# Up stages: nine of eleven gated-product tiles turned by transposing DMAs in place of TensorE

## The chip, the cores and the metric

One core of one Trainium2 chip runs the whole program. The metric is the device time in microseconds (us) of one execution; several executions give a median. Profiles are of one execution. TensorE is called PE, VectorE DVE, ScalarE ACT, GpSimd POOL and SyncE SP, as in the profile.

## The reference

One layer of an encoder on 256 tokens of width 2048: a gated feed-forward block, a mixing block and a second gated feed-forward block, each between two RMS norms. The change lies in the two feed-forward blocks:

```python
def swiglu(h, w_gate, w_up, w_down):
    return (jax.nn.silu(h @ w_gate) * (h @ w_up)) @ w_down

h = swiglu(rmsnorm(x, ffn1_pre_g[l]), ffn1_w_gate[l], ffn1_w_up[l], ffn1_w_down[l])
x = x + 0.5 * rmsnorm(h, ffn1_post_g[l])
```

with `w_gate` and `w_up` 2048x5632 and `w_down` 5632x2048, all float32. The gated product `silu(h @ w_gate) * (h @ w_up)` is 256x5632.

## The kernel before

Every float32 operand is split into a high part in a rounded format (`hi`, an ACT copy) and the remainder (`lo`, a DVE subtraction), and each product is made of three matmuls, hi*hi, hi*lo and lo*hi, each 128 rows by 512 columns.

An **up stage** (`f` = 0 and 1, one for each feed-forward block) computes the gated product in eleven tiles `j` = 0 to 10 of 512 columns. Tile 0 (`first_tile`) is plain. In tiles 1 to 10 half of the contraction is plain, in eight half-steps `half(b, j, 0)` to `half(b, j, 7)` (weights in the ring `raw`, split to `whi` and `wlo`, 12 matmuls each), and half goes through four groups `products(f, j, 0)` to `products(f, j, 3)` of seven products of sums of weight blocks (a Strassen-like scheme with 7 products for 8; 21 matmuls each). Their weights lie in two areas, `srawA` and `srawB`, used in turn; group 0 of a tile always uses B. Each area is loaded by two DMAs of 512 KB (`sums` on SP, lines 309 and 311); ACT copies the blocks (`block_hi`, L505) and the sums (`sum_hi`, L516); DVE makes the sums (L915 to L918) and the remainders (L932, L939). For group 0 of tiles 2 to 10 the sums are made by POOL (L430 to L433) instead.

At the end of a tile's group 3 the partial products in the PSUM banks 4 to 7 are added into banks 0 to 3 by eight DVE additions (`combine`, L1079), which begin when ACT has copied bank 4 to `U` (L659). Then ACT takes the silu of banks 0 and 1 into the tile `nat` (`silu`, L601), and DVE multiplies it by banks 2 and 3 (`gated`, L1068). `nat` then holds 2 x 128 tokens by 512 columns. It must be turned (tokens to the free side) to be the stationary operand of the down stage: PE does that one tile later, in `hidden(f, j - 1)` between `half(b, j, 6)` and `half(b, j, 7)`, with eight 128x128 transposes (L1663) into banks 4 and 5, and ACT copies these to `hT` (`hidden_out`, L563, two copies). `hT` is split to `hT_hi` and `hT_lo` only at the end of the stage.

The order in each engine is written out by hand, and every engine works in order. PE in tile `j` (2 to 10):

```python
half 0, products 0, half 1, half 2, products 1, half 3, half 4, products 2,
half 5, products 3, half 6, hidden(f, j - 1), half 7
```

`products(f, j + 1, 0)` waits for `h_ok` of the first half of tile `j` (`gated`'s first instruction), besides the remainders of its weights. SP issues each load when the buffer that it overwrites has been used: `half(j + 1, 0)` when PE has done `half 4` of tile `j`, `sums(j + 1, 0)` when PE has done two and four of the seven products of group 2, `half(j + 1, 1)` when it has done `half 5`, `sums(j + 1, 1)` in group 3. ACT's order around that point is `block_hi(f, j + 1, 0)`, the copy to `U`, `hi` of `half(j + 1, 1)`, `sum_hi(f, j + 1, 0)`, `silu(b, j)`, `hidden_out(f, j - 1)`. DVE's is `combine(f, j)`, `lo` of `half(j + 1, 1)`, `block_lo(f, j + 1, 0)`, `sum_lo(f, j + 1, 0)`, `gated(b, j)`.

Of the kernel before, what the change touches and what calls it, by code (L numbers as in the profile page):

```python
# [55 lines left out]
RORDER = (6, 4, 2, 3, 0, 1, 7, 5)  # L56
HORDER = (0, 1, 4, 2, 5, 6, 3, 7, 8, 9, 10)
HPLACE = {5: 4, 8: 5, 11: 6, 14: 3, 16: 7, 19: 8, 23: 9, 27: 10}
NS = len(PAIRS)
UP = 16 + 2 * PLAIN * (FTILES - 1)  # L60
NQ = NS * (FTILES - 1)
# [59 lines left out]
def build(nc, x_d, g1pre_d, w1g_d, w1u_d, w1d_d, g1post_d, mixpre_d, win_d, lb_d, gnorm_d,  # L121
          wpool_d, psc_d, wout_d, mixpost_d, g2pre_d, w2g_d, w2u_d, w2d_d, g2post_d, out_d):
    f32 = mybir.dt.float32
    f32r = mybir.dt.float32r
    i32 = mybir.dt.int32
    ACT = mybir.ActivationFunctionType
    AX = mybir.AxisListType
# [10 lines left out]
    wlo2 = at("wlo2", 72, [P, 2, 1024], f32r)  # L138
    whi2 = at("whi2", 80, [P, 2, 1024], f32r)
    hT = at("hT", 64, [P, FC, SEQ])  # L140
    hT_lo = at("hT_lo", 64, [P, FC, SEQ], f32r)
    hT_hi = at("hT_hi", 108, [P, FC, SEQ], f32r)
    sraw = [at("srawA", 16, [P, 7, NT]), at("srawB", 108, [P, 7, NT])]
# [65 lines left out]
    with ExitStack() as ctx:  # L209
# [20 lines left out]
        vcol_tr, vcol_ok = sem("vcol_tr"), sem("vcol_ok")  # L230
        silu_ok, h_ok = sem("silu_ok"), sem("h_ok")
        h_tr, h_hi, h_lo = sem("h_tr"), sem("h_hi"), sem("h_lo")
        y_done, y_free, y_sq = sem("y_done"), sem("y_free"), sem("y_sq")

        ms_ok, r_ok = sem("ms_ok"), sem("r_ok")
# [42 lines left out]
        def _(sp):  # L278
# [9 lines left out]
            def up(b, w):  # L288
                f = 0 if b == U1 else 1
                rows = [m[0].rearrange("(c p) f -> p c f", p=P) for m in w]  # L290

                def part(m, pair, j):
                    return rows[m][:, 2 * pair:2 * pair + 2, j * NT:(j + 1) * NT]

                def half(j, h):
                    i, m = half_of(j, h)
                    load(b + 16 + 2 * PLAIN * (j - 1) + h, part(m, NS + i, j))

                def sums(j, s):
                    q = NS * (j - 1) + s  # L300
                    a = area(q)
                    early = (3, 7) if s == 1 else (2, 4)
                    for m, col, products in ((0, B11, early[0]), (1, T1, early[1])):
                        if q >= 2:
                            sp.wait_ge(p_done, 7 * (NQ * f + q - 2) + products)
                        elif q == 1:
                            sp.wait_ge(w_used, b + 12)
                        if col == B11:
                            sp.dma_start(sraw[a][:, B11:B11 + 2, :], part(0, PAIRS[s], j)).then_inc(s_in[a], 16)
                        else:  # L310
                            sp.dma_start(sraw[a][:, T1:T1 + 2, :], part(1, PAIRS[s], j)).then_inc(s_in[a], 16)

                for h in range(16):
                    if not f and h in (1, 2, 6, 8):
                        load_x({1: 1, 2: 2, 6: 3, 8: 4}[h])
                    load(b + h, part(h % 2, h // 2, 0))
                    if h == (11 if f else 9):
                        sums(1, 0)
                half(1, 0)
                half(1, 1)  # L320
                sums(1, 1)
                half(1, 2)
                half(1, 3)
                for j in range(1, FTILES):
                    half(j, 4)
                    sums(j, 2)
                    half(j, 5)
                    half(j, 6)
                    sums(j, 3)
                    half(j, 7)  # L330
                    if j < FTILES - 1:
                        half(j + 1, 0)
                        sums(j + 1, 0)
                        half(j + 1, 1)
                        sums(j + 1, 1)
                        half(j + 1, 2)
                        half(j + 1, 3)
# [151 lines left out]
        def _(act):  # L489
# [58 lines left out]
            def unit_hi(step, g0, u):  # L548
# [7 lines left out]
                                               ACT.Copy, scale=vcol[:, g0 + k:g0 + k + 1])  # L556
                ins.then_inc(u_hi, 1)

            def hidden_out(f, j):

                for c in range(2):
                    act.wait_ge(h_tr, 2 * (FTILES * f + j) + 1 + c)
                    nc.scalar.activation(flat(hT[:, 4 * j + 2 * c:4 * j + 2 * c + 2, :]), ps[4 + c][:],  # L563
                                         ACT.Copy).then_inc(h_ev, 1)

# [27 lines left out]
            def silu(b, j):  # L593
                f, k = (0, 0) if b == U1 else (1, 4)
                act.wait_ge(w_used, b + 16 + 2 * PLAIN * j - 1)
                if j == 0:
                    act.wait_ge(r_ok, 7 if f else 1)
                else:
                    act.wait_ge(h_tr, 2 * (FTILES * f + j))
                for t in range(TOK):  # L600
                    nc.scalar.activation(nat[:, t, :], ps[t][:], ACT.Silu,  # L601
                                         scale=rr[:, k, t:t + 1]).then_inc(silu_ok, 1)
# [33 lines left out]
            def up_tile(b, j):  # L636

                f = 0 if b == U1 else 1
                pp = (FTILES - 1) * f + j - 1
                if j == 1:  # L640
                    silu(b, 0)
                block_hi(f, j, 1)
                half_hi(b, j, 2)
                sum_hi(f, j, 1)
                half_hi(b, j, 3)
                block_hi(f, j, 2)
                half_hi(b, j, 4)
                sum_hi(f, j, 2)
                half_hi(b, j, 5)
                half_hi(b, j, 6)  # L650
                block_hi(f, j, 3)
                sum_hi(f, j, 3)
                half_hi(b, j, 7)
                hi(b + 16 + 2 * PLAIN * j)
                if j < FTILES - 1:
                    block_hi(f, j + 1, 0)
                act.wait_ge(p_done, 7 * (NQ * f + NS * j - 1) + 1)
                act.wait_ge(post_ok, 8 * pp)
                nc.scalar.activation(U[0][:], ps[4][:], ACT.Copy).then_inc(p1_ok, 1)  # L659
                hi(b + 16 + 2 * PLAIN * j + 1)  # L660
                if j < FTILES - 1:
                    sum_hi(f, j + 1, 0)
                else:
                    hidden_hi(f, 0)
                silu(b, j)
                hidden_out(f, j - 1)
                if j == FTILES - 1:
                    d = b + UP
                    hidden_hi(f, 1)
                    hi(d + 2)  # L670
                    hi(d + 3)
                    hi(d + 4)
# [814 lines left out]
        def _(pe):  # L1487
# [193 lines left out]

            def hidden(f, j):
                pe.wait_ge(h_ok, 2 * (FTILES * f + j + 1))
                if j:
                    pe.wait_ge(h_ev, 2 * (FTILES * f + j))
                transpose_tile(nat, 0, (4, 5), h_tr, True)

# [45 lines left out]
            def products(f, j, s):  # L1733
# [4 lines left out]
                    pe.wait_ge(sprep_ok, 2 * f + 2)  # L1738
                if s == 0:
                    pe.wait_ge(h_ok, 2 * (FTILES * f + j - 1) + 1)  # L1740
                    if j >= 2:
                        pe.wait_ge(h_ev, 2 * (FTILES * f + j - 1))
                for n in (1, 6, 2, 7, 5, 4, 3) if s == NS - 1 else (1, 2, 5, 3, 6, 7, 4):
                    product(n, q, s == 0 and n in (1, 3, 5, 6, 7)).then_inc(p_done, 1)

# [19 lines left out]
            def up(b):  # L1765
                f = 0 if b == U1 else 1
                first_tile(b)
                for j in range(1, FTILES):
# [12 lines left out]
                    half(b, j, 5)  # L1781
                    products(f, j, 3)
                    half(b, j, 6)
                    pe.wait_ge(post_ok, 8 * ((FTILES - 1) * f + j - 1) + 6)
                    hidden(f, j - 1)
                    half(b, j, 7)

            def second_pair(d, b):
# [211 lines left out]
```

## Time and profile before

| | us |
|---|---|
| median of 3 runs | 1763.24 (1762.8 to 1765.05) |
| profiled execution, its own time | 1763.91 |
| its span | 1762.2 |
| PE busy | 1750.7 (99%) |
| DVE busy | 1454.3 (83%) |
| ACT busy | 962.3 (55%) |
| POOL busy | 148.6 (8%) |
| eight tile periods of the first up stage, group 0 of tile 2 to group 0 of tile 10 | 333.84 |
| the same of the second up stage | 334.71 |

Busy time is the union of an engine's instructions. Successive matmuls of PE overlap, and the ends of matmuls are modelled, so that PE looks busy even across a wait of some tenths of a us: what a PE instruction costs, and where PE waits, is read from the distance of one start to the next. The timeline gives start, duration, engine and line; in brackets stands the idle time of that engine before the instruction and what ended it. `SPq` rows are SP's issues of DMAs.

### The profile page before, as it was taken

How to read it: one execution, taken by the hardware profiler on the slowest of the kernel's cores; microseconds unless marked ns; L12 is line 12 of the kernel's file. 1: busy time of each engine (PE TensorE's matmuls, PEld its weight loads, DVE VectorE, ACT ScalarE, POOL GpSimd, SP SyncE). 2: the span in 40 equal slices, each digit the busy share in tenths (PEclk: the TensorE clock that was granted, in tenths of full speed). 3: DMA queues.
4: the chain of work that ended last, by engine and by line, in shares of the span. 5: the costliest groups of instructions: out<-in, count | busy, mean ns of one | idle time of the engine just before them, and what ended most of it. 6: DMA issues, size and time to landing. Idle time of an engine off the chain costs nothing.

```text
span 1762.2 us, 20077 instructions
## 1 busy us (share of the span) xinstructions
PE 1750.7 (99%) x7988; PEld 1451.3 (82%) x7988; DVE 1454.3 (83%) x1437; ACT 962.3 (55%) x1028; POOL 148.6 (8%) x186
## 2 busy tenths in 40 slices
PE   9999999999999999999999999999999999999998
PEld 7888888888888888888888888888888888888886
DVE  6999999999988767766856558999999999887666
ACT  5655565555555445745444447555555555564543
POOL 0011111111000000260001000111111111000000
PEclk9999999999999999999999999999999999999999
DMA  8566666666566566665554655666666666565664
GB/s 287 182 203 202 202 202 199 198 207 208 180 204 202 197 199 202 217 184 174 162 149 151 206 184 184 196 202 204 206 199 201 200 200 210 182 201 194 202 202 154
DMA packets 155773, 345.36 MB, mean 196 GB/s; under 512 B 10568, under 2 KB 11152, under 8 KB 155296
## 3 DMA queue, kind: packets, MB, share of 16 engines
q1 hardware_dynamic: 154832, 339.79, 61.4%
q0 software_dynamic: 736, 4.26, 0.6%
q8 instruction: 63, 1.03, 0.2%
q14 instruction: 30, 0.25, 0.0%
q10 hardware_dynamic: 112, 0.03, 0.0%
HBM read 341.94 MB, written 2.10 MB: 195 GB/s over the span
## 4 chain that ended last, share of the span: by engine, by line
PE 96%; DVE 1%; DMA 1%; ACT 1%; issue 1%; DVEq 0%; POOLq 0%; POOL 0%; ACTq 0%
PE ps L1493 22%; PE ps L1495 22%; PE ps L1494 22%; PE ps L1728 7%; PE ps L1730 7%; PE ps L1729 7%; PE ps L1802 2%; PE ps L1805 2%; PE ps L1804 2%; PE ps L1663 1%; PE ps L1905 1%; DMA raw<-in_ffn_w_down_dram 0%; PE ps L1589 0%; PE ps L1512 0%; DMA srawB<-in_ffn_w_up_dram 0%
## 5 line engine op out<-in xcount | busy, mean ns | idle before, releaser
L899 DVE TENSOR_TENSOR wlo<-raw,whi 128x1024 fp32r<-128x1024 f32 x440 | 540.9, 1248 | 152.5 <-ACT whi L495 151.4
L495 ACT ACTIVATE whi<-raw 128x1024 fp32r<-128x1024 f32 x440 | 456.6, 1056 | 269.2 <-DMA raw<-in_ffn_w_down_dram 155.1
L1493 PE MATMUL ps<-whi,xT_hi 128*128 128x512 f32 x1080 | 426.2, 395 | 0.1
L1495 PE MATMUL ps<-whi,xT_lo 128*128 128x512 f32 x1080 | 420.9, 390 | 0.0
L1494 PE MATMUL ps<-wlo,xT_hi 128*128 128x512 f32 x1080 | 420.5, 389 | 0.0
L1493 PE MATMUL ps<-whi,hT_hi 128*128 128x512 f32 x672 | 262.2, 390 | 0.0
L1495 PE MATMUL ps<-whi,hT_lo 128*128 128x512 f32 x672 | 261.5, 389 | 0.0
L1494 PE MATMUL ps<-wlo,hT_hi 128*128 128x512 f32 x672 | 261.4, 389 | 0.0
L1493 PEld LDWEIGHTS ps<-whi,xT_hi 128*128 128x128 f32 x1080 | 202.8, 188 | 43.4 <-issue 1.0
L1495 PEld LDWEIGHTS ps<-whi,xT_lo 128*128 128x128 f32 x1080 | 202.7, 188 | 42.9
L1494 PEld LDWEIGHTS ps<-wlo,xT_hi 128*128 128x128 f32 x1080 | 202.9, 188 | 40.1
L1493 PEld LDWEIGHTS ps<-whi,hT_hi 128*128 128x128 f32 x672 | 126.1, 188 | 26.6 <-DVE wlo L899 0.6
L1495 PEld LDWEIGHTS ps<-whi,hT_lo 128*128 128x128 f32 x672 | 126.1, 188 | 26.2
L1494 PEld LDWEIGHTS ps<-wlo,hT_hi 128*128 128x128 f32 x672 | 126.1, 188 | 26.1
L516 ACT ACTIVATE shiA<-srawA 128x2048 fp32r<-128x2048 f32 x40 | 76.9, 1922 | 100.5 <-DVE srawA L918 100.5
L516 ACT ACTIVATE shiB<-srawB 128x2048 fp32r<-128x2048 f32 x40 | 76.8, 1921 | 79.1 <-POOL srawB L433 52.1
L505 ACT ACTIVATE shiB<-srawB 128x1536 fp32r<-128x1536 f32 x40 | 59.6, 1491 | 90.6 <-DMA srawB<-in_ffn_w_up_dram 90.6
L939 DVE TENSOR_TENSOR sloA<-srawA,shiA 128x2048 fp32r<-128x2048 f32 x40 | 91.5, 2288 | 3.9 <-ACT shiA L516 3.9
L939 DVE TENSOR_TENSOR sloB<-srawB,shiB 128x2048 fp32r<-128x2048 f32 x40 | 91.3, 2282 | 0.0
L505 ACT ACTIVATE shiA<-srawA 128x1536 fp32r<-128x1536 f32 x40 | 59.9, 1499 | 44.4 <-DMA srawA<-in_ffn_w_up_dram 44.3
L1079 DVE TENSOR_TENSOR U<-ps,U 128x512 f32<-128x512 f32 x80 | 53.1, 684 | 36.0 <-ACT U L659 31.1
L430 POOL TENSOR_TENSOR srawB<-srawB 128x512 f32<-128x512 f32 x18 | 23.3, 1293 | 657.7 <-ACT U L659 657.7
(220 smaller groups left out, 2526.1 us busy)
## 6 DMA issues: line engine op xcount, KB each, us to landing
raw<-in_ffn_w_down_dram SPq DMA_DIRECT2D x136, 512.0 KB, 3.8
raw<-in_ffn_w_gate_dram SPq DMA_DIRECT2D x96, 512.0 KB, 3.7
raw<-in_ffn_w_up_dram SPq DMA_DIRECT2D x96, 512.0 KB, 3.7
raw<-in_w_in_dram SPq DMA_DIRECT2D x80, 512.0 KB, 3.6
srawB<-in_ffn_w_gate_dram SPq DMA_DIRECT2D x40, 512.0 KB, 4.7
srawB<-in_ffn_w_up_dram SPq DMA_DIRECT2D x40, 512.0 KB, 4.9
srawA<-in_ffn_w_gate_dram SPq DMA_DIRECT2D x40, 512.0 KB, 4.5
srawA<-in_ffn_w_up_dram SPq DMA_DIRECT2D x40, 512.0 KB, 4.6
```

The source lines that it names most:

```text
L495: nc.scalar.activation(hi_of(g), raw_of(g), ACT.Copy).then_inc(hi_ready, 1)
L505: nc.scalar.activation(flat(shi[a][:, B22:B21 + 1, :]), flat(sraw[a][:, B22:B21 + 1, :]), ACT.Copy).then_inc(s_hi, 1)
L516: nc.scalar.activation(flat(shi[a][:, T2:T1 + 1, :]), flat(sraw[a][:, T2:T1 + 1, :]), ACT.Copy).then_inc(s_hi, 1)
L899: V.tensor_tensor(lo_of(g), raw_of(g), hi_of(g).bitcast(f32), ALU.subtract).then_inc(lo_ready, 1)
L939: V.tensor_tensor(flat(slo[a][:, T2:T1 + 1, :]), flat(sraw[a][:, T2:T1 + 1, :]), flat(shi[a][:, T2:T1 + 1, :]).bitcast(f32), ALU.subtract) ...
L1079: V.tensor_tensor(out[:], a[:], b[:], ALU.add).then_inc(post_ok, 1)
L1493: mm(bank, a_hi, w_hi, start=start, stop=False, skip_group_check=skip)
L1494: mm(bank, a_hi, w_lo, start=False, stop=False, skip_group_check=skip)
L1495: return mm(bank, a_lo, w_hi, start=False, stop=stop, skip_group_check=skip)
L1728: mm(ps[bank][:], l_hi, shi[a][:, col, :], start=start, stop=False, skip_group_check=True)
L1729: mm(ps[bank][:], l_hi, slo[a][:, col, :], start=False, stop=False, skip_group_check=True)
L1730: return mm(ps[bank][:], l_lo, shi[a][:, col, :], start=False, stop=q % NS == NS - 1, skip_group_check=True)
```

## The change

For tiles 0 to 8 of both up stages (`XBAR` = 9) PE's turning and ACT's copy out of PSUM go. In their place ACT copies each token half of `nat`, read as 16-bit numbers, to `h_parts`, all low (or high) halves of the words first and then the others (`hidden_parts`, two copies of 1024 elements); SP issues two transposing DMAs of 256 KB from `h_parts` to `h_turned` (`turn`, after `sums(j + 1, 0)` and ahead of `half(j + 1, 1)`), and one tile later ACT puts the halves together into `hT` (`hidden_joined`, two copies of 1024 elements). Tiles 9 and 10 are turned by PE as before, since the two new buffers lie where these tiles' `hT` will stand. The waits follow: `silu` no longer waits for the transposes, and group 0 of a tile no longer for `hT`'s copies.

```diff
...
 HPLACE = {5: 4, 8: 5, 11: 6, 14: 3, 16: 7, 19: 8, 23: 9, 27: 10}
+XBAR = FTILES - 2
 NS = len(PAIRS)
...
     f32r = mybir.dt.float32r
+    u16 = mybir.dt.uint16
     i32 = mybir.dt.int32
...
     hT = at("hT", 64, [P, FC, SEQ])
+    h_parts = at("h_parts", 104, [P, TOK, 2 * NT], u16)
+    h_turned = at("h_turned", 100, [P, 8, SEQ], u16)
     hT_lo = at("hT_lo", 64, [P, FC, SEQ], f32r)
...
         h_tr, h_hi, h_lo = sem("h_tr"), sem("h_hi"), sem("h_lo")
+        h_parted, h_turn = sem("h_parted"), sem("h_turn")
         y_done, y_free, y_sq = sem("y_done"), sem("y_free"), sem("y_sq")
...
                             sp.dma_start(sraw[a][:, T1:T1 + 2, :], part(1, PAIRS[s], j)).then_inc(s_in[a], 16)
+
+                def turn(j):
+
+                    n = XBAR * f + j
+                    if n:
+                        sp.wait_ge(h_ev, 2 * (FTILES * f + j))
+                    for t in range(TOK):
+                        sp.wait_ge(h_parted, 2 * n + t + 1)
+                        sp.dma_start(h_turned[:, :, t * P:(t + 1) * P], h_parts[:, t, :],
+                                     transpose=True).then_inc(h_turn, 16)
 
...
                         sums(j + 1, 0)
+                        turn(j - 1)
                         half(j + 1, 1)
...
 
+            def hidden_parts(f, j, t):
+
+                n = XBAR * f + j
+                act.wait_ge(h_ok, 2 * (FTILES * f + j) + t + 1)
+                if n:
+                    act.wait_ge(h_turn, 32 * n)
+                nc.scalar.activation(h_parts[:, t, :].rearrange("p (two n) -> p two n", two=2),
+                                     nat[:, t, :].bitcast(u16).rearrange("p (n two) -> p two n", two=2),
+                                     ACT.Copy).then_inc(h_parted, 1)
+
+            def hidden_joined(f, j, c):
+
+                act.wait_ge(h_turn, 32 * (XBAR * f + j + 1))
+                nc.scalar.activation(
+                    hT[:, 4 * j + 2 * c:4 * j + 2 * c + 2, :].bitcast(u16).rearrange("p k (n two) -> p two k n", two=2),
+                    h_turned[:].rearrange("p (two k) n -> p two k n", two=2)[:, :, 2 * c:2 * c + 2, :],
+                    ACT.Copy).then_inc(h_ev, 1)
+
             def hidden_out(f, j):
...
                 for c in range(2):
-                    act.wait_ge(h_tr, 2 * (FTILES * f + j) + 1 + c)
+                    act.wait_ge(h_tr, 2 * (2 * f + j - XBAR) + 1 + c)
                     nc.scalar.activation(flat(hT[:, 4 * j + 2 * c:4 * j + 2 * c + 2, :]), ps[4 + c][:],
...
                     act.wait_ge(r_ok, 7 if f else 1)
-                else:
-                    act.wait_ge(h_tr, 2 * (FTILES * f + j))
+                elif j > XBAR:
+                    act.wait_ge(h_tr, 2 * (2 * f + j - XBAR))
                 for t in range(TOK):
...
                 half_hi(b, j, 2)
+                if j >= 2:
+                    hidden_joined(f, j - 2, 0)
                 sum_hi(f, j, 1)
...
                 half_hi(b, j, 4)
+                if j >= 2:
+                    hidden_joined(f, j - 2, 1)
                 sum_hi(f, j, 2)
...
                 half_hi(b, j, 6)
+                if j <= XBAR:
+                    hidden_parts(f, j - 1, 0)
                 block_hi(f, j, 3)
+                if j <= XBAR:
+                    hidden_parts(f, j - 1, 1)
                 sum_hi(f, j, 3)
...
                 silu(b, j)
-                hidden_out(f, j - 1)
+                if j > XBAR:
+                    hidden_out(f, j - 1)
                 if j == FTILES - 1:
...
                 pe.wait_ge(h_ok, 2 * (FTILES * f + j + 1))
-                if j:
+                if j > XBAR:
                     pe.wait_ge(h_ev, 2 * (FTILES * f + j))
...
                     pe.wait_ge(h_ok, 2 * (FTILES * f + j - 1) + 1)
-                    if j >= 2:
-                        pe.wait_ge(h_ev, 2 * (FTILES * f + j - 1))
                 for n in (1, 6, 2, 7, 5, 4, 3) if s == NS - 1 else (1, 2, 5, 3, 6, 7, 4):
...
                     half(b, j, 6)
-                    pe.wait_ge(post_ok, 8 * ((FTILES - 1) * f + j - 1) + 6)
-                    hidden(f, j - 1)
+                    if j > XBAR:
+                        pe.wait_ge(post_ok, 8 * ((FTILES - 1) * f + j - 1) + 6)
+                        hidden(f, j - 1)
                     half(b, j, 7)
...
```

## Rows read from the trace of the kernel before

**Rows 1.** The page, part 1: an engine's busy time, share and instructions.
```profile
PE 1750.7 (99%) x7988; PEld 1451.3 (82%) x7988; DVE 1454.3 (83%) x1437; ACT 962.3 (55%) x1028; POOL 148.6 (8%) x186
```

**Rows 2.** Timeline of PE around one turning, first up stage: start, duration, line.
```profile
93.19 0.39 PE L1495 MATMUL ps<-whi,xT_lo 128*128 128x512 f32 x1
93.42 1.03 PE L1663 MATMUL ps<-ident,nat 128*128 128x128 f32 x8
94.21 0.47 PE L1493 MATMUL ps<-whi,xT_hi 128*128 128x512 f32 x1
94.52 0.39 PE L1494 MATMUL ps<-wlo,xT_hi 128*128 128x512 f32 x1
```

**Rows 3.** Busy time by windows: length; busy and count by engine; granted clock; DMA.
```profile
99.78:433.62 333.84, 333.84 (x1505) 276.59 (x1504) 313.83 (x281) 190.65 (x169) 41.43 (x32) 1.00 0.66 202
1146.22:1480.93 334.71, 334.64 (x1506) 276.51 (x1504) 314.30 (x281) 190.80 (x169) 41.40 (x32) 1.00 0.66 201
...
252.50:254.00 1.50, 1.50 (x9) 1.23 (x7) 0.90 (x1) 1.28 (x1) 0.00 (x0) 1.00 0.00 0
```

**Rows 4.** Timeline of SP, one tile: second load of area B, then half 1.
```profile
248.30 0.37 SPq L311 DMA_DIRECT2D srawB<-in_ffn_w_up_dram  x1
253.06 0.37 SPq L286 DMA_DIRECT2D raw<-in_ffn_w_up_dram  x1
```

**Rows 5.** Timeline of ACT, the same tile.
```profile
236.90 1.92 ACT L516 ACTIVATE shiB<-srawB 128x2048 fp32r<-128x2048 f32 x1 [1.79 <-DVE srawB L918]
...
243.12 1.49 ACT L505 ACTIVATE shiA<-srawA 128x1536 fp32r<-128x1536 f32 x1 [2.41 <-DMA srawA<-in_ffn_w_up_dram]
246.88 1.92 ACT L516 ACTIVATE shiA<-srawA 128x2048 fp32r<-128x2048 f32 x1 [2.27 <-DVE srawA L918]
...
252.72 1.49 ACT L505 ACTIVATE shiB<-srawB 128x1536 fp32r<-128x1536 f32 x1 [2.02 <-DMA srawB<-in_ffn_w_up_dram]
...
256.69 1.06 ACT L495 ACTIVATE whi<-raw 128x1024 fp32r<-128x1024 f32 x1 [2.00 <-DMA raw<-in_ffn_w_up_dram]
```

**Rows 6.** Timeline of DVE, the same tile, from `combine` to `gated`.
```profile
254.72 0.69 DVE L1079 TENSOR_TENSOR U<-ps,U 128x512 f32<-128x512 f32 x1 [1.32 <-ACT U L659]
...
259.55 1.79 DVE L899 TENSOR_TENSOR wlo<-raw,whi 128x1024 fp32r<-128x1024 f32 x1
...
262.92 2.28 DVE L939 TENSOR_TENSOR sloB<-srawB,shiB 128x2048 fp32r<-128x2048 f32 x1
...
265.13 1.40 DVE L1068 SCALAR_TENSOR_TENSOR nat<-ps,rr,nat 128x512 f32<-128x512 f32 x2
```

**Rows 7.** Timeline of DVE: first addition of `combine`, three of eighteen tiles.
```profile
88.18 0.69 DVE L1079 TENSOR_TENSOR U<-ps,U 128x512 f32<-128x512 f32 x1 [0.45 <-ACT U L659]
...
1218.48 0.69 DVE L1079 TENSOR_TENSOR U<-ps,U 128x512 f32<-128x512 f32 x1 [2.20 <-ACT U L659]
...
1468.94 0.69 DVE L1079 TENSOR_TENSOR U<-ps,U 128x512 f32<-128x512 f32 x1 [1.28 <-ACT U L659]
```

**Rows 8.** Timeline of PE: first product of the next tile's group 0, same three.
```profile
99.78 0.39 PE L1728 MATMUL ps<-shiB,xT_hi 128*128 128x512 f32 x1
...
1229.72 0.47 PE L1728 MATMUL ps<-shiB,xT_hi 128*128 128x512 f32 x1
...
1480.93 0.39 PE L1728 MATMUL ps<-shiB,xT_hi 128*128 128x512 f32 x1
```

**Rows 9.** ACT copies by line: count, busy and mean; L820: minimum, median, maximum.
```profile
L495 ACT ACTIVATE whi<-raw 128x1024 fp32r<-128x1024 f32 x440 | 456.6, 1056 | 269.2 <-DMA raw<-in_ffn_w_down_dram 155.1 <-DMA raw<-in_w_out_dram 39.2 <-DMA raw<-in_w_in_dram 36.5
L563 ACT ACTIVATE hT<-ps 128x512 f32<-128x512 f32 x44 | 23.8, 601 | 0.0
...
L820 ACT ACTIVATE kP<-kR x14: 615/634/702, 827.2 to 885.0; 128x512 f32<-128x512 f32 x14
```

**Rows 10.** The page, parts 3 and 6: SP's DMA queue; loads' time to landing.
```profile
q1 hardware_dynamic: 154832, 339.79, 61.4%
...
raw<-in_ffn_w_gate_dram SPq DMA_DIRECT2D x96, 512.0 KB, 3.7
```

## The prediction

> **What bounds the kernel now.** I read the page's busy shares first: PE is busy for 1750.7 us, 99% of the span [rows 1], so at first sight every PE instruction removed is time won. The second view is the table by windows: eight tile periods of the first up stage take 333.84 us (41.73 each), of the second 334.71 (41.84), at a granted clock of 1.00 (the level of 2.4 GHz), with DVE busy for 94% of them, ACT for 57% and the DMA engines for 66% [rows 3]. The third is the timeline of one tile, engine by engine, read from start to start, since modelled ends hide PE's short waits.
>
> The timelines show a second path that is nearly as long as PE's own. In the tile whose `combine` begins at 254.72, SP issues the last load of area B at 248.30, when PE has done the fourth product of group 2 [rows 4]; ACT idles 2.02 us until it lands, copies the blocks at 252.72 and then bank 4 [rows 5]; `combine` starts at 254.72 after DVE idled 1.32 us for that copy; then come eight additions, `lo` at 259.55, `block_lo`, `sum_lo` at 262.92 and `gated` at 265.13 [rows 6]. Group 0 of the next tile waits for the first of `gated`'s two instructions. Nothing on DVE waits from 254.72 on. The distance from the start of `combine` to PE's first product of the next group 0 is therefore the test: 1229.72 - 1218.48 = 11.24 us in the tightest tiles, 99.78 - 88.18 = 11.60 in the first and 1480.93 - 1468.94 = 11.99 in the last of eighteen [rows 7, 8]. In six of the eighteen it is within 0.05 us of 11.24: there PE already waits for DVE, and its first matmul takes up to 0.47 us in place of 0.39 [rows 8]. Over all eighteen the distance exceeds 11.24 by 0.32 us in the mean, 5.8 us in sum (3.4 in the first stage's nine tiles, 2.4 in the second's).
>
> **The change part by part.** *PE.* From the matmul before a turning to the second one after it takes 94.52 - 93.19 = 1.33 us; two plain steps of 0.23 (93.19 to 93.42) are 0.45, so a turning costs PE 0.88 us [rows 2]. Eighteen are removed: 15.8 us if PE alone sets the pace, a period of 40.85.
>
> But the removed stretch lies between `half 6` and `half 7`, that is after `products 3`, and so beside the path just described, not on it. The loop is: first product of group 0, PE's work up to the fourth product of group 2, load of area B, ACT's two copies, `combine` to `gated`, first product of the next group 0. No turning lies in it. Its length is the tile period less what PE's start comes later than 11.24 us: over the sixteen periods of [rows 3] the sum is 668.55 us, the excess in their closing tiles 4.9 us, which leaves 663.7, or 41.48 a tile. That is over 40.85. So PE arrives 0.88 us earlier, and waits at group 0 for all of it but the 0.32 us. Gain: 5.8 us (eighteen tiles, the first of each stage with its 0.36 and 0.61). The removed waits for `h_ev` and `h_tr` give nothing: on ACT `silu` follows `sum_hi` with no gap, and on PE `gated` ends last. So the time removed from PE turns into a wait for `h_ok` of `gated`, and behind that, PE itself would be next.
>
> *ACT.* Removed: two copies of 0.60 a tile (L563). Added: four copies of 1024 elements. A copy of as many elements takes 1.056 us (L495); for strides the nearest row is L820, 0.615 to 0.702 for 512 elements against 0.601 from PSUM, so a stride adds at most 0.1 for 512 and I take 1.06, bounds 1.0 and 1.4 (twice the 0.702) [rows 9]. What hides them: each stands ahead of an instruction for which ACT idled. The copy to parts for token half 0 stands ahead of L505 at 243.12 (idle 2.41), the second ahead of L516 at 246.88 (2.27), the joining copy for the second pair ahead of L516 at 236.90 (1.79, the smallest) [rows 5]; the first joining copy stands ahead of L516 in the same way. With 1.0 to 1.4 in each gap DVE sees nothing: cost 0. If a copy took over 1.79 us, DVE would get `shi` later, and up to the idle time ahead of `combine` (0.45 to 2.20 [rows 7]) that too would vanish; beyond, each us a tile is 18 us.
>
> *SP and its queue.* Two transposing DMAs a tile are issued after 248.30 + 0.37, and ahead of `half 1`, whose buffer comes free at 253.06 [rows 4]: 4.4 us in which SP only waited. The second copy to parts follows L505 and ends at 243.12 + 1.49 + 1.06 = 245.67, so SP does not wait for ACT. Queued behind the two on SP are `half 1`, `sums 1`, `half 2`; the first counts, since `combine` is followed by its `lo`. Its load was issued at 253.06, ACT had copied it at 256.69 + 1.06 = 257.75 [rows 5], DVE took it at 259.55 [rows 6]: 1.80 us of slack. So issuing the pair is free up to 4.4 + 1.8 = 6.2 us. In the queue, the DMA engines were idle from 252.50 to 254.00 (share 0.00 [rows 3]), so 1.5 + 1.8 = 3.3 us of transfer for the pair is free; from there on each us is a us of every tile, 18 us in all.
>
> No row shows a transposing DMA. Issue: from 0.37 us (a plain one [rows 4]) to 64 x 0.37 = 23.7 each, if every 16 partitions by 128 columns cost a plain issue. Transfer: the queue moved 339.79 MB in 154832 packets in 61.4% of 16 engines' 1762.2 us, 112 ns for a packet of 2.19 KB [rows 10]. By bytes 256 KB are 120 packets over 16 engines, 0.84 us; by pieces, if each run of 256 bytes costs a packet, 64 x 112 ns = 7.2 us. I take the lower side for both, up to 2 us an issue and 1 us a transfer: one instruction issues each, as a plain load, and it reads rows of 2 KB, the plain load's packet. Every value under 3.1 an issue and 1.65 a transfer gives the same cost, 0. Below nothing it can't go: no load is removed. By the other ends a pair costs 14.4 - 3.3 = 11.1 us a tile in the queue, or 47.4 - 6.2 = 41.2 on SP.
>
> SP's rows put 0.37 us on a plain issue [rows 4]. The Trainium skill, "DMA: Bandwidth & Descriptors", section "Why a DMA increments its semaphore by 16 and not by 1" (its part on descriptor generation), gives for generations before the newest 262,144 cycles for a turning of 8,192 blocks within SBUF, 32 a block, against 512 for a plain DMA; as an estimate from that page, 64 blocks would be four plain issues, 1.5 us each, and the sum would stay as it is.
>
> *The rest.* The area B loads of group 0 are issued ahead of the pair, so they land as before. The buffers lie on `hT`'s unused end. `hidden_joined` needs the pair only behind the next group 0, at 254.72 + 11.24, 17 us after its issue.
>
> **The sum.** 1763.91 - 5.8 = 1758.1 us on the profiled execution's own time (span 1762.2 and 1.7 around it). The median of the runs is 0.67 below that execution: 1757.4.
>
> **Rivals.**
> - *PE sets the pace after all*: the loop shrinks too, for instance because area B's loads land sooner. Then 1763.24 - 15.8 = 1747.4. Against it: the six tiles in which PE waits already. Chance 0.07.
> - *The pair holds up the queue*: mechanism, the load of `half 1` lands late, ACT and DVE's `lo` with it, and everything up to `gated`. It decides from 3.3 us a pair in the queue (or 6.2 on SP); the gain is gone at 3.6. With 2.5 us a transfer, three times the byte rate: 5.0 - 3.3 = 1.7 x 18 = 31 - 5.8, giving 1788. Chance 0.25 for 1765 to 1800. For it: DVE has only 1.8 us there and the queue 66% load; against: SP's and the queue's idle gap at that very place.
> - *The pair moves piece by piece*: 11.1 x 18 - 5.8 = +194 us, 1957. Chance 0.11. The Trainium skill, "VectorE: DVE Perf Modes", section "The three transpose paths", puts one 128x128 block by DMA at 1309 ns; eight to a DMA would make, as an estimate from that page, 21 us a pair, and speaks for this side. Another of its pages, "Advanced Engine Details and Errata", section "X-Bar Transpose (TRN2)", holds such DMAs to be as fast as plain ones. No run here shows either yet.
> - *No change*: a delay of some tenths in the queue or of ACT's copies eats the 0.32 us a tile: 1760 to 1765. Chance 0.12.
> - *Forecast*: 0.45, its own range 1754 to 1761 (loads landing 0.2 us a tile earlier or later).
>
> **How the numbers follow.** About 0.2%, 3.5 us, is what a measurement of this kernel can tell from no change. Faster by more: 0.41 of the forecast's 0.45 and the 0.07, 0.48. Within: 0.12, the forecast's other 0.04 and 0.02 of the second rival, 0.18. Slower: 0.34. The range leaves out PE's pace (0.07) and the piecewise case (0.11): 1752 to 1800.
>
> **What would show it.** Right: the distance from `combine` to group 0 at 11.24 in nearly all eighteen tiles, with PE waiting about 0.55 us there; a period of 41.4 to 41.6; ACT's four copies at about 1.06 in gaps; the pair issued in under 4.4 us and landed before `half 1`. Wrong: `lo` of `half 1` waiting on ACT and that on its load (the queue rival); a period of 40.85 with PE free of waits (PE's pace); DVE waiting for `shi` (ACT's copies). The forecast fails if the pair takes over 3.3 us in the queue.

## The result and the profile after

| | before | after |
|---|---|---|
| median of 7 runs, us | 1763.24 | 1768.28 (1766.54 to 1770.53) |
| ratio after to before | | 1.0029 [1.002, 1.0039] |
| profiled execution, its span, us | 1763.91, 1762.2 | 1770.53, 1768.8 |

The changed kernel is slower by 0.29%, 5.0 us, where 5.8 us were to be won. Line numbers have moved: area loads L314 and L316, `half` loads L291, `turn` L325, `block_hi` L521, `sum_hi` L532, `silu` L635, copy to `U` L701, `combine` L1122, `gated` L1111, half-steps L1536 to L1538, products L1771.

From the page of the changed kernel: engines' busy time (part 1), packets (part 2), SP's queue (part 3), shares of the chain that ended last (part 4).

```profile
PE 1745.1 (99%) x7844; PEld 1434.1 (81%) x7844; DVE 1453.8 (82%) x1437; ACT 1022.7 (58%) x1064; POOL 147.5 (8%) x186
...
DMA packets 193788, 354.78 MB, mean 201 GB/s; under 512 B 48584, under 2 KB 49168, under 8 KB 193312
...
q1 hardware_dynamic: 192848, 349.23, 64.7%
...
PE 83%; POOL 5%; DMA 5%; ACT 3%; issue 2%; DVE 0%; POOLq 0%; DVEq 0%
```

PE has lost the 144 transposes [rows 1], and still counts as 99% busy. The chain tells more: PE has 83% of it, where the kernel before has 96%, and DMA and POOL have 5% each, where before DMA had 1% and POOL nothing. The same eight tile periods as in [rows 3], by windows (columns as there):

```profile
100.29:438.37 338.08, 332.09 (x1440) 268.41 (x1441) 314.10 (x281) 217.90 (x185) 41.41 (x32) 1.00 0.73 212
1151.52:1487.49 335.97, 331.44 (x1440) 268.75 (x1441) 314.20 (x281) 218.03 (x185) 41.50 (x32) 1.00 0.73 213
```

They take 4.24 and 1.26 us longer than before, 5.5 in all: the loss lies in these stretches, at the same granted clock of 1.00, with more idle time on PE (6.0 and 4.5 us). Next the tile of [rows 4 to 6], on SP, ACT, DVE and PE in turn (start, duration, engine, line; in brackets the idle time before it):

```profile
250.78 0.37 SPq L316 DMA_DIRECT2D srawB<-in_ffn_w_up_dram  x1
251.25 5.12 SPq L325 DMA_TRANSPOSE h_turned<-h_parts  x2
256.41 0.58 SPq L291 DMA_DIRECT2D raw<-in_ffn_w_up_dram  x1
```

```profile
256.54 1.49 ACT L521 ACTIVATE shiB<-srawB 128x1536 fp32r<-128x1536 f32 x1 [3.37 <-DMA srawB<-in_ffn_w_up_dram]
257.94 0.58 ACT L701 ACTIVATE U<-ps 128x512 f32<-128x512 f32 x1
260.63 1.06 ACT L511 ACTIVATE whi<-raw 128x1024 fp32r<-128x1024 f32 x1 [2.12 <-DMA raw<-in_ffn_w_up_dram]
```

```profile
258.54 0.69 DVE L1122 TENSOR_TENSOR U<-ps,U 128x512 f32<-128x512 f32 x1 [2.67 <-ACT U L701]
...
263.34 1.80 DVE L942 TENSOR_TENSOR wlo<-raw,whi 128x1024 fp32r<-128x1024 f32 x1
...
268.94 1.40 DVE L1111 SCALAR_TENSOR_TENSOR nat<-ps,rr,nat 128x512 f32<-128x512 f32 x2
```

```profile
265.68 0.39 PE L1538 MATMUL ps<-whi,xT_lo 128*128 128x512 f32 x1
266.73 0.47 PE L1536 MATMUL ps<-whi,xT_hi 128*128 128x512 f32 x1 [0.66 <-ACT nat L635]
...
269.31 0.39 PE L1538 MATMUL ps<-whi,xT_lo 128*128 128x512 f32 x1
269.82 0.47 PE L1771 MATMUL ps<-shiB,xT_hi 128*128 128x512 f32 x1
```

Start to start: area B's last load is issued at 250.78 and its copy on ACT begins at 256.54, 5.76 us later, where it was 252.72 - 248.30 = 4.42 before. ACT stood idle until it landed (3.37 us), and DVE until ACT had made the copy behind it (2.67 us). From `combine` at 258.54 to group 0 at 269.82 there are 11.28 us. So the step of the loop that has grown is the landing of a load that is issued *ahead* of the pair of transposing DMAs. This tile is a strong case. The table gives the loop's steps as means of the sixteen periods that begin at tiles 2 to 9 of both stages, each worked out from starts in the timelines; for the kernels with another name, see the experiments. The step from issue to `block_hi` is called the landing below. Single landings scatter about their mean (standard deviation 0.2 to 0.4 us), so that a mean of sixteen is good to about 0.1 us.

| kernel | group 0 to issue of B's last load | issue to `block_hi` | issue to `combine` | `combine` to group 0 (least to most) | period |
|---|---|---|---|---|---|
| before | 23.35 | 4.89 | 6.89 | 11.54 (11.23 to 11.99) | 41.78 |
| after | 23.41 | 5.43 | 7.43 | 11.29 (11.27 to 11.30) | 42.13 |
| e1_no_turn | 23.42 | 4.89 | 6.90 | 11.29 | 41.60 |
| e2_plain_copy | 23.42 | 5.48 | 7.48 | 11.28 | 42.19 |
| e8_half_copy | 23.42 | 5.34 | 7.34 | 11.28 | 42.05 |
| e7_before_copy | 23.41 | 5.57 | 7.57 | 11.25 (11.22 to 11.55) | 42.23 |
| e3_turn_later | 23.42 | 4.84 | 6.85 | 11.29 | 41.56 |
| e6_before_hok | 23.31 | 4.74 | 6.74 | 11.66 (11.40 to 12.05) | 41.71 |
| e4_late_hok | 23.31 | 5.23 | 7.23 | 11.03 (11.00 to 11.05) | 41.57 |
| e5_later_hok | 23.31 | 4.76 | 6.77 | 11.03 | 41.11 |
| e9_silu_split | 23.39 | 4.90 | 6.90 | 10.67 (10.52 to 11.01) | 40.96 |

Two columns of it hold the result. The distance from `combine` to group 0 has shrunk to its minimum in every tile, as it would where the loop binds. And the landing step has grown by 0.54 us. The first gives back 0.25 us a period, the second takes 0.54, and the first column takes 0.06: the period grows by 0.35, and sixteen times that is 5.6 us.

### The profile page after: what moved, and what is told of

Read it like the earlier page. It is cut to its first block, busy times and chain, and to the rows that moved or that the text cites. A ratio compares the mean times of both kernels' runs of the same rounds, so it can differ in the third digit from the quotient of the medians.

```text
span 1768.8 us, 19876 instructions
## 1 busy us (share of the span) xinstructions
PE 1745.1 (99%) x7844; PEld 1434.1 (81%) x7844; DVE 1453.8 (82%) x1437; ACT 1022.7 (58%) x1064; POOL 147.5 (8%) x186
## 2 busy tenths in 40 slices
DMA packets 193788, 354.78 MB, mean 201 GB/s; under 512 B 48584, under 2 KB 49168, under 8 KB 193312
## 3 DMA queue, kind: packets, MB, share of 16 engines
q1 hardware_dynamic: 192848, 349.23, 64.7%
## 4 chain that ended last, share of the span: by engine, by line
PE 83%; POOL 5%; DMA 5%; ACT 3%; issue 2%; DVE 0%; POOLq 0%; DVEq 0%
PE ps L1536 20%; PE ps L1538 20%; PE ps L1537 19%; PE ps L1771 5%; PE ps L1773 5%; PE ps L1772 5%; DMA srawB<-in_ffn_w_up_dram 5%; ACT shiB L532 2%; PE ps L1844 2%; PE ps L1847 2%; PE ps L1846 2%; POOL srawB L447 1%; POOL srawB L449 1%; POOL srawB L446 1%; POOL srawB L448 1%
## 5 line engine op out<-in xcount | busy, mean ns | idle before, releaser
L1536 PE MATMUL ps<-whi,xT_hi 128*128 128x512 f32 x1080 | 427.2, 396 | 11.1 <-ACT nat L635 10.1
L1538 PE MATMUL ps<-whi,xT_lo 128*128 128x512 f32 x1080 | 421.1, 390 | 0.0
L1536 PE MATMUL ps<-whi,hT_hi 128*128 128x512 f32 x672 | 261.9, 390 | 0.0
L1538 PE MATMUL ps<-whi,hT_lo 128*128 128x512 f32 x672 | 261.5, 389 | 0.0
L1536 PEld LDWEIGHTS ps<-whi,xT_hi 128*128 128x128 f32 x1080 | 202.7, 188 | 65.2 <-issue 19.3
L1538 PEld LDWEIGHTS ps<-whi,xT_lo 128*128 128x128 f32 x1080 | 202.7, 188 | 43.1
L1538 PEld LDWEIGHTS ps<-whi,hT_lo 128*128 128x128 f32 x672 | 126.1, 188 | 26.1
L1536 PEld LDWEIGHTS ps<-whi,hT_hi 128*128 128x128 f32 x672 | 126.1, 188 | 26.0
L532 ACT ACTIVATE shiA<-srawA 128x2048 fp32r<-128x2048 f32 x40 | 76.9, 1922 | 78.6 <-DVE srawA L961 78.6
L521 ACT ACTIVATE shiB<-srawB 128x1536 fp32r<-128x1536 f32 x40 | 59.6, 1490 | 95.8 <-DMA srawB<-in_ffn_w_up_dram 95.8
L532 ACT ACTIVATE shiB<-srawB 128x2048 fp32r<-128x2048 f32 x40 | 76.8, 1919 | 53.5 <-POOL srawB L449 44.3
L1122 DVE TENSOR_TENSOR U<-ps,U 128x512 f32<-128x512 f32 x80 | 53.1, 683 | 44.4 <-ACT U L701 39.4
L521 ACT ACTIVATE shiA<-srawA 128x1536 fp32r<-128x1536 f32 x40 | 59.6, 1491 | 27.3 <-DMA srawA<-in_ffn_w_up_dram 27.3
```

The source lines that it names most:

```text
L521: nc.scalar.activation(flat(shi[a][:, B22:B21 + 1, :]), flat(sraw[a][:, B22:B21 + 1, :]), ACT.Copy).then_inc(s_hi, 1)
L532: nc.scalar.activation(flat(shi[a][:, T2:T1 + 1, :]), flat(sraw[a][:, T2:T1 + 1, :]), ACT.Copy).then_inc(s_hi, 1)
L1122: V.tensor_tensor(out[:], a[:], b[:], ALU.add).then_inc(post_ok, 1)
L1536: mm(bank, a_hi, w_hi, start=start, stop=False, skip_group_check=skip)
L1538: return mm(bank, a_lo, w_hi, start=False, stop=stop, skip_group_check=skip)
```

## The experiments

The theory after the result: the pair's traffic, whichever kind it is, delays the load that was issued just before it in the same queue; the loop passes that delay on in full. Rivals: ACT's four copies or PE's earlier arrival move the landing; or it is something peculiar to transposing DMAs. Of the times measured below, those of e1, e2 and e7 lie 0.6 to 1.9 us above the range expected for the queue theory, and e4 missed altogether.

**e1_no_turn**: everything of the change but the transposing DMAs; the product goes on unturned.

```diff
                         sums(j + 1, 0)
-                        turn(j - 1)
                         half(j + 1, 1)
...
                 if n:
-                    act.wait_ge(h_turn, 32 * n)
+                    act.wait_ge(h_ev, 2 * (FTILES * f + j))
...
-                act.wait_ge(h_turn, 32 * (XBAR * f + j + 1))
+                act.wait_ge(h_parted, 2 * (XBAR * f + j + 1))
...
-                    h_turned[:].rearrange("p (two k) n -> p two k n", two=2)[:, :, 2 * c:2 * c + 2, :],
+                    h_parts[:, c, :].rearrange("p (two k n) -> p two k n", two=2, k=2),
```

> The changed kernel without its transposing DMAs: ScalarE's four copies a tile stay, and the joining copies read the parts as they stand, so that the product goes on unturned (this part of the computation is left out). Queue theory (the two transposing DMAs in flight lengthen the last load of area B for group 0, which lies in the loop group 0 - load - combine - gated - group 0): that load lands again 4.7 to 5.0 us after its issue in place of 5.4 to 5.5, the tile period is 41.4 to 41.6 us, the time 1757 to 1759 us. Copies theory (the added copies, or PE's earlier arrival itself, make the loads land later, whatever is in the queue): landing stays at 5.4, the time at 1767 to 1769.

Measured: 1760.1 us, 0.9979 [0.997, 0.9988] of before. Landing is back at 4.89 us, with ACT's copies in place and PE's turnings gone. So neither of these delays the load, and ACT's copies cost nothing that shows.

**e2_plain_copy**: in place of each transposing DMA a plain copy of the same 256 KB; the product goes on unturned.

```diff
-                        sp.dma_start(h_turned[:, :, t * P:(t + 1) * P], h_parts[:, t, :],
-                                     transpose=True).then_inc(h_turn, 16)
+                        dst = h_turned[:].rearrange("p (two m) n -> p two (m n)", two=2)[:, :, NT * t:NT * (t + 1)]
+                        sp.dma_start(dst, h_parts[:, t, :].rearrange("p (two n) -> p two n", two=2)).then_inc(h_turn, 16)
```

> The changed kernel with a plain DMA copy of the same 256 KB in the place of each transposing DMA (the turning is left out). If any 512 KB a tile put behind area B's load lengthen it: 1766 to 1769 us, landing 5.4. If it is the transposing kind (its small pieces, its issue of 1.2 to 4.7 us): the plain issue takes 0.37 us, landing 4.8 to 5.1, the time 1757 to 1762. Copies theory: 1767 to 1769 as well, with landing unaffected by the DMA's kind.

Measured: 1770.94 us, 1.0049 [1.0037, 1.0062]; landing 5.48. Plain copies cost as much as the transposing ones, so the rival of a peculiar kind falls.

**e3_turn_later**: the whole change, with the pair issued one group later, behind `sums(j + 1, 1)`.

```diff
                         sums(j + 1, 0)
-                        turn(j - 1)
                         half(j + 1, 1)
                         sums(j + 1, 1)
+                        turn(j - 1)
                         half(j + 1, 2)
```

> The changed kernel with the pair issued two loads later on SP, behind the loads of area A for group 1, so that it isn't in flight with area B's load for group 0. Queue theory: landing of that load 4.7 to 5.0, period 41.4 to 41.6, 1757 to 1760 us, if group 1's loads have some 3 us to spare; if they have not, the period is set there and the time lies above 1765 with PE waiting at group 1. Copies theory: 1767 to 1769.

Measured: 1759.7 us, 0.9977 [0.9967, 0.9987]; landing 4.84, period 41.56. SP's timeline of this kernel in the same tile shows the pair behind the loads of area A, and `half 1` again 4.76 us behind the last load of area B, as in [rows 4]:

```profile
248.47 0.37 SPq L316 DMA_DIRECT2D srawB<-in_ffn_w_up_dram  x1
253.23 0.37 SPq L291 DMA_DIRECT2D raw<-in_ffn_w_up_dram  x1
255.27 0.37 SPq L314 DMA_DIRECT2D srawA<-in_ffn_w_gate_dram  x1
257.99 0.37 SPq L316 DMA_DIRECT2D srawA<-in_ffn_w_up_dram  x1
258.46 4.62 SPq L325 DMA_TRANSPOSE h_turned<-h_parts  x2
```

The place alone turns a loss of 0.29% into a gain of 0.23%. The pair still takes SP 4.62 us there, and still loads the queue, but the load just ahead of it is now one of area A, and the period shows no delay from it.

**e7_before_copy**: the kernel before, PE's turnings and all, with two plain copies of 256 KB a tile issued at the place of the pair, into memory that is unused then. (Not shown: the place and the semaphore of the copies, and ACT's wait for the last of them.)

```diff
...
+                def turn(j):
+
+                    n = (FTILES - 2) * f + j
+                    sp.wait_ge(sprep_ok, 2 * f + 2)
+                    if n:
+                        sp.wait_ge(h_turn, 32 * n)
+                    for t in range(TOK):
+                        sp.dma_start(h_turned[:, t, :], x[:, t, 0:NT]).then_inc(h_turn, 16)
...
                         sums(j + 1, 0)
+                        turn(j - 1)
                         half(j + 1, 1)
...
```

> The kernel before, TensorE's turning and all, with two plain DMA copies of 256 KB a tile (of x into an unused place, read by nobody) put where the change issues its pair; nothing else is added. Queue theory: area B's load lands 0.5 to 0.8 us later, the loop grows to about 42.1 us and passes PE's 41.75, the time is 1767 to 1770 us: the DMAs alone cost all of the loss. Copies theory (added ScalarE copies or PE's earlier arrival lengthen the loads): 1762 to 1764, no change.

Measured: 1770.58 us, 1.0045 [1.0031, 1.0059]. The DMAs alone, with nothing else of the change, cost 7 us. SP's and ACT's timelines of this kernel, the same tile:

```profile
250.56 0.37 SPq L313 DMA_DIRECT2D srawB<-in_ffn_w_up_dram  x1
251.02 1.11 SPq L322 DMA_DIRECT2D h_turned<-x  x2
```

```profile
256.15 1.49 ACT L517 ACTIVATE shiB<-srawB 128x1536 fp32r<-128x1536 f32 x1 [3.20 <-DMA srawB<-in_ffn_w_up_dram]
```

The load issued at 250.56 is used 5.59 us later, against 4.42 in the same tile without the copies. SP is done with issuing the copies at 252.13, so it is not SP's time that delays it. The 0.68 us of later landing (5.57 - 4.89) meet a slack of 0.29 that the kernel before had between `combine` and group 0 (11.54 - 11.25); with the 0.06 in the first column the period is longer by 0.45.

**e8_half_copy**: one plain copy of 256 KB a tile in place of the pair; the turning is left out.

```diff
-                    for t in range(TOK):
-                        sp.wait_ge(h_parted, 2 * n + t + 1)
-                        sp.dma_start(h_turned[:, :, t * P:(t + 1) * P], h_parts[:, t, :],
-                                     transpose=True).then_inc(h_turn, 16)
+                    sp.wait_ge(h_parted, 2 * n + 1)
+                    sp.dma_start(h_turned[:, 0:4, :],
+                                 h_parts[:, 0, :].rearrange("p (k n) -> p k n", k=4)).then_inc(h_turn, 16)
...
```

> The changed kernel with one plain copy of 256 KB a tile in the place of the pair (the second half is joined from the parts, the turning is left out). Queue theory with a cost in proportion to the bytes: landing 5.15 to 5.3 us, between the 5.0 without and the 5.5 with both, the time 1764 to 1767 us. If only the second of the two DMAs, or a fixed cost of any DMA in that place, counts: 1760 or 1769 to 1771.

Measured: 1766.87 us, 1.0019 [1.001, 1.0028]; landing 5.34. With nothing behind the load it lands in 4.89, with 256 KB in 5.34, with 512 KB in 5.48 (e2). By the times, one copy costs 6.8 us over e1 (1766.87 - 1760.1) and two cost 10.8 (1770.94 - 1760.1): the delay grows with what is added, and is neither a fixed cost of any DMA there nor a cost of the second alone. Whether it grows in proportion is open, since 0.45 and 0.59 differ by no more than the scatter of the landings.

The other four runs ask what binds once the load lands in time. **e4_late_hok** moves PE's wait for `gated` from the first product of group 0 to the fourth; **e6_before_hok** makes the same edit to the kernel before (where the wait for `h_ev` stays).

```diff
-                if s == 0:
-                    pe.wait_ge(h_ok, 2 * (FTILES * f + j - 1) + 1)
                 for n in (1, 6, 2, 7, 5, 4, 3) if s == NS - 1 else (1, 2, 5, 3, 6, 7, 4):
+                    if s == 0 and n == 3:
+                        pe.wait_ge(h_ok, 2 * (FTILES * f + j - 1) + 1)
```

> The changed kernel with PE's wait for the first half of gated moved from ahead of group 0's first product to ahead of its fourth (the first that writes a bank that gated reads). Loop theory (group 0's start after combine sets the period): the distance from combine to group 0 falls from 11.29 to about 10.6 us, which sum_lo then sets, the period by 0.65, eighteen tiles by 12 us: 1755 to 1758 us. If PE's own work or another load sets the period: no change, 1767 to 1769.

> The kernel before with only PE's wait for gated moved in the same way. Loop theory: with the turning on PE the loop is as long as PE's own work only in some tiles, so the edit takes away the few short waits at group 0 and no more: 1761 to 1763.5 us. If the wait itself were worth its 0.3 us in every tile whatever PE does: 1757 to 1759.

e6 measured 1763.06 us, 0.9999 [0.999, 1.0008]: relaxing the loop gives nothing where PE itself is as slow. e4 measured 1761.82, 0.9991 [0.9982, 1.0], which missed what was expected of it: the distance fell from 11.29 only to 11.03, not further. (Its landing of 5.23, 0.20 under the changed kernel's, is not explained.) In ACT's and PE's timelines of e4, the same tile, a second path is seen:

```profile
261.56 1.92 ACT L532 ACTIVATE shiB<-srawB 128x2048 fp32r<-128x2048 f32 x1 [2.40 <-POOL srawB L449]
263.38 1.25 ACT L635 ACTIVATE nat<-ps,rr 128x512 f32<-128x512 f32 x2
```

```profile
264.19 0.47 PE L1536 MATMUL ps<-whi,xT_hi 128*128 128x512 f32 x1 [0.66 <-ACT nat L635]
```

ACT waits for POOL's sums (which wait for the same load), copies them in `sum_hi`, and only then takes the silu; PE's `half 0` of the next tile writes the banks that the silu reads, so it waits for that. In the changed kernel this wait is already there, in the row at 266.73 above.

**e5_later_hok** joins the edits of e3 and e4. **e9_silu_split** adds to e5 that ACT takes the silu of the first token half ahead of `sum_hi(f, j + 1, 0)`:

```diff
                 if j < FTILES - 1:
+                    silu(b, j, (0,))
                     sum_hi(f, j + 1, 0)
+                    silu(b, j, (1,))
                 else:
                     hidden_hi(f, 0)
-                silu(b, j)
+                    silu(b, j)
...
```

> The changed kernel with both edits: the pair issued behind group 1's loads, and PE's wait for gated moved to ahead of group 0's fourth product. Loop theory: the parts add, 23.3 from group 0 to the load's issue, 6.9 from there to combine, 11.02 from combine to group 0, a period of 41.2 us in place of the 41.56 of the pair-later kernel, 1753 to 1756 us. If the pair-later kernel is already at another limit: 1758 to 1760.

> The kernel of both edits (pair later, late wait for gated), and on ScalarE the silu of the first token half set ahead of the sum copy for group 0 that waits for GpSimd, in place of behind it. In the kernel of both edits PE still waits some 0.3 us a tile for that silu at half 0 of the next tile, and this wait sets 11.02 us from combine to group 0. Loop theory: the distance falls to about 10.6 us, where sum_lo ends, the loop to 40.7 and PE's own 40.85 takes over: 1746 to 1750 us, with no PE wait left. If the wait for silu is only a sign of another limit (the loads, VectorE's 39.3 us of work a tile): 1752 to 1754.

e5: 1753.12 us, 0.9941 [0.9929, 0.9954]. e9: 1748.22 us, 0.9908 [0.9892, 0.9925], faster than the kernel before by 16 us and than the changed one by 20. ACT's and PE's timelines of e9, the same tile:

```profile
257.71 0.69 ACT L635 ACTIVATE nat<-ps,rr 128x512 f32<-128x512 f32 x1 [2.57 <-PE ps L1540]
258.44 1.92 ACT L532 ACTIVATE shiB<-srawB 128x2048 fp32r<-128x2048 f32 x1
260.27 0.67 ACT L635 ACTIVATE nat<-ps,rr 128x512 f32<-128x512 f32 x1
```

```profile
263.42 0.50 PE L1773 MATMUL ps<-shiB,xT_hi 128*128 128x512 f32 x1 [0.28 <-DVE sloB L984]
```

The first silu now runs in ACT's idle time, as soon as PE has filled the banks; PE is left with 0.28 us at group 0, for DVE's remainders of the weights. The period is 40.96, against the 40.85 that the prediction gave for PE alone.

## Why the prediction was wrong, point by point

- **PE's turning, 0.88 us each, 15.8 in all: right.** With the loop cut in three places (e9) the kernel gains 1764.22 - 1748.22 = 16.0 us. The periods account for 18 x (41.78 - 40.96) = 14.8 of it. The pace of 40.85 went by the first stage alone; the mean of both gives 41.78 - 0.88 = 40.90, and e9 is 0.06 above that.
- **The loop, not PE, sets the pace: right.** `combine` to group 0 lies between 11.27 and 11.30 in all sixteen periods, and lengthening one step of the loop lengthens the period one for one (e1 to after: landing +0.54, period +0.53).
- **"The area B loads of group 0 are issued ahead of the pair, so they land as before": wrong. This is the step that failed.** They land 0.54 us later on the mean (4.89 to 5.43), and e7 shows that DMAs at that place do this without any other part of the change. I had checked each load *behind* the pair and its slack, and held what was ahead of it in the queue to be safe. The load is on the very loop that the prediction had named as binding, so it had no slack at all: 41.60 (e1) and 0.54 make 42.14, measured 42.13. In eighteen tiles the 0.54 come to 9.7 us, which the sum put at nothing.
- **The gain without that, 5.8 us: mis-sized.** e1 and e3 win 3.4 and 3.8 us on their own runs of the kernel before (1763.5). Their period is 41.60 and 41.56, not 41.48: the minimum of the distance is 11.29 rather than 11.24, and group 0 to the issue takes 23.42 rather than 23.35. Together that is 0.12 a tile, 2.2 us in eighteen. Why these two steps are longer was not looked into. With both terms the sum would be 1757.4 + 9.7 + 2.2 = 1769.3; the median is 1768.28.
- **The slower rival had the right queue and the wrong load.** "The load of `half 1` lands late" did not happen: its copy on ACT was done at 260.63 + 1.06 = 261.69 and DVE took it at 263.34, so 1.65 of the 1.80 us of slack were left. The pair was issued in 5.12 us, within the 6.2 that were free. The time came out in that rival's range by another way. The rival's room in the queue was read too wide, though: the 1.5 us of idle DMA engines [rows 3] belong to a tile whose load landed in 4.42, the second quickest of sixteen, where the mean is 4.89.
- **Where PE waits: half right.** I had it wait 0.55 us at group 0. It waits mainly at two places, as the rows of PE show: for the silu at `half 0` (266.73 - 265.68 = 1.05 in place of some 0.23), and 0.51 at group 0, 0.28 more than a plain step. Over the sixteen periods the two waits are 0.79 and 0.26 us in the mean. The price of the silu path is what made e4 miss. That `gated` ends last was true of group 0 alone.
- **ACT's copies: right.** By shape, from the table of groups (count, busy and mean ns):

```profile
L588 ACT ACTIVATE hT<-h_turned 128x1024 uint16<-128x1024 uint16 x36 | 49.0, 1360 | 0.0
...
L581 ACT ACTIVATE h_parts<-nat 128x1024 uint16<-128x1024 uint16 x36 | 37.4, 1040 | 0.0
```

1.04 and 1.36 us, within the bounds of 1.0 and 1.4 and the gaps of 1.79 and more, and no stall came of them (e1).

- **The transposing DMA: issue and transfer were both above what I took, and neither decided.** The answer on L325 of the changed kernel (duration in ns: minimum, median, maximum) and its time to landing:

```profile
L325 SPq DMA_TRANSPOSE h_turned<-h_parts x36: 1242/2536/4719, 81.8 to 1470.9; - x36
...
DMA to landing us min/median/max: 4.7/5.9/7.2
```

An issue takes 1.24 us at its shortest and 2.54 in the median, where up to 2 was taken, and a pair took SP 4.4 to 6.0 us, where under 4.4 was to be a sign of being right. The queue's share went from 61.4% [rows 10] to 64.7% of 16 engines: (0.647 x 1768.8 - 0.614 x 1762.2) / 36 = 1.7 us of it for each DMA, where I took 1. A pair's 3.4 to 3.5 us is just over the 3.3 at which the prediction was to fail, but `half 1` kept its slack, so it did not fail by that. The piecewise rival had the number of pieces right, 1024 packets of 256 B a DMA, and their price wrong: 27 ns each in the mean of the trace's packet records, where it took the 112 of a whole packet.

The Trainium skill, "Advanced Engine Details and Errata", section "X-Bar Transpose (TRN2)", holds transposing DMAs to be as fast as plain ones. By the kernel's time this agrees: plain copies give 1770.94 (e2). By the engines' time in the queue it does not: 1.7 us a DMA, against 0.74 for a plain copy of e2 (256 packets of 1 KB at 46 ns). The 10.5 us a DMA, half of the prediction's estimate from the Trainium skill, "VectorE: DVE Perf Modes", section "The three transpose paths", did not show: from issue to landing a DMA took 5.9 us in the median. The four plain issues (1.5 us) estimated from the Trainium skill, "DMA: Bandwidth & Descriptors", section "Why a DMA increments its semaphore by 16 and not by 1", stand near the shortest issue of 1.24.

## What to carry to other kernels

Work taken from the fullest engine pays only down to the next loop through the other engines; find that loop by a start-to-start distance that is the same, at its minimum, in many tiles, and then follow every load in it. A DMA that is added to a queue costs not only those behind it: place it where the load just ahead of it has slack. After one such cut, look for the second wait before pricing the next (here the silu behind `sum_hi`), since each cut gave only the distance to the next path.

## What the runs showed of the hardware that was not expected

A load of 512 KB is delayed by DMAs issued after it on the same queue, 0.1 us behind the end of its own issue: by 0.45 us for a plain 256 KB, by 0.59 for two (e8, e2), by 0.54 for two transposing ones; each mean is good to about 0.1 us. The DMA engines' rates in the same tile, by windows, first of the kernel before (its load is issued at 248.30), then of the changed one (250.78); the last three columns are clock, DMA share and GB/s:

```profile
250.30:251.30 1.00, 1.00 (x7) 0.81 (x6) 1.00 (x2) 0.40 (x1) 0.00 (x0) 1.00 1.03 399
251.30:252.50 1.20, 1.20 (x7) 1.01 (x6) 1.20 (x2) 0.00 (x0) 0.00 (x0) 1.00 0.47 179
```

```profile
252.80:253.80 1.00, 1.00 (x6) 0.81 (x6) 1.00 (x2) 0.37 (x1) 0.00 (x0) 1.00 0.86 285
253.80:254.80 1.00, 1.00 (x6) 0.84 (x5) 1.00 (x2) 0.00 (x0) 0.00 (x0) 1.00 1.11 347
254.80:255.80 1.00, 1.00 (x6) 0.81 (x5) 1.00 (x1) 0.00 (x0) 0.00 (x0) 1.00 1.81 170
```

From 2 us after the issue, the engines first moved 399 GB/s and then fell idle; with the pair behind it they moved 285, and were still busy 4 us after the issue. The near explanation is that the load's last pieces share the engines with the pair's. The packets of the first window of each, and of the second of the changed kernel, show that this is not all:

```profile
DMA packets 205, 0.40 MB, mean 399 GB/s; under 512 B 10, under 2 KB 10, under 8 KB 205
```

```profile
DMA packets 147, 0.28 MB, mean 285 GB/s; under 512 B 8, under 2 KB 8, under 8 KB 147
DMA packets 276, 0.35 MB, mean 347 GB/s; under 512 B 121, under 2 KB 121, under 8 KB 276
```

The pair's data move in packets of 256 B. In the window with 285 GB/s there is none of them: its eight small packets are of 4 B. Over the sixteen periods the pair's first packet starts 3.2 to 3.8 us after the load's issue. But already in the third us after it, only 162 packets of 2 KB start in the mean, against 183 in the kernel before and 182 in e1. So a part of the delay, some 0.2 of the 0.54 us by the packets that are missing 3 us after the issue (384 begun, against 426 before and 418 in e1), arises before any data of the pair move. What causes this part was not found, and issuing the pair from another engine's queue was not tried.

A transposing DMA of 256 KB also makes many small packets: those under 512 B went from 10568 on the page of before to 48584, 1056 for each of the 36, for 9.44 MB more in the queue [rows 10]. And the second issue of a pair takes SP several us: 2.7 to 4.7 in the eighteen pairs, against 1.2 to 2.4 for the first. Why is not shown. The two took 5.12 us in the tile shown, against 1.11 for two plain copies at the same place (e7).
